# Products of a constant tile in TensorE's waits, and gates alternated with scores, in a two-layer decoder step

## What was changed

A tile `WARM` of 128 x 256 ones is set by VectorE at the start. `keep(b, n)` issues n products of it (128 x 128 as weights, 256 columns) into a bank that has been claimed for what comes next and that the next product writes from scratch, so their results are never read. Calls of it stand in front of waits: 13 ahead of the first input, 3 ahead of two of the turned S5 inputs, 7 around the turns ahead of the gates, 3 ahead of the retention norm's variance; in each layer 1, 1, 2, 2 and 2 in norm, router, dispatch and the first expert pair, 3 or 5 ahead of the second norm's scale, 2 ahead of the odd projections; 5 ahead of the recurrence, 4 in each of its first two blocks ahead of the chunk states, 2 ahead of the probabilities of 7 of the 8 heads; 12 in the samples' attention, 2 behind it, and 5 ahead of the output rows. The claim of the bank moves ahead of the wait with them; at two places of `beside` that would claim a bank themselves, the bank that took the products is passed on. In the even layer the four projections of the gates are issued one behind each head's scores instead of all after them, the wait for the gates' weights moves ahead of the scores, and VectorE makes the samples' retention sum before the product of the gates instead of after it.

```diff
@@ -250,6 +250,7 @@
         S = sb("scratch", [P, SCRATCH])
+        WARM = sb("warm", [P, 2 * P])
         banks = [ctx.enter_context(nc.psum_tensor(f"bank{i}", [P, 512], F32)) for i in range(8)]
@@ -640,9 +641,10 @@
 
-            def latents_turned(c0, r, name):
-
-                b = W.claim()
+            def latents_turned(c0, r, name, b=None):
+
+                if b is None:
+                    b = W.claim()
                 for k in range(2):
@@ -686,10 +688,12 @@
 
-            def probs_turned(h):
-
+            def probs_turned(h, b=None):
+
+                if b is None:
+                    b = W.claim()
+                    keep(b, 2)
                 pe.wait_ge(ev("p_ready"), 3 * h + 3)
-                b = W.claim()
                 for j, (j0, rj) in enumerate(PT):
@@ -719,12 +723,12 @@
 
-            def beside(tt, k=None):
+            def beside(tt, k=None, b=None):
 
...
                     if part_ == 0 and 0 < h <= MH:
-                        probs_turned(h - 1)
+                        probs_turned(h - 1, b)
                     if part_ == 0 and h < MH:
@@ -778,18 +782,20 @@
                 elif k == 13:
-                    latents_turned(NPR, NB, "cs8")
+                    latents_turned(NPR, NB, "cs8", b)
                 elif k == 14:
...
             pe.wait_ge(a_free, A.n)
+            held = W.claim()
+            keep(held, 5)
             pe.wait_ge(ev("wkv_in"), 1)
...
                 for src in (ATF, BLF, KLF, XV):
-                    b = W.claim()
+                    b = held if tt == 0 and src is ATF else W.claim()
                     for m in range(4):
@@ -884,6 +890,9 @@
                     pe.matmul(q, VTK[:r, hs], RKT[:r, h % 2, h // 2, 0:r], start=False, stop=True, skip_group_check=True)
+                spare = W.claim() if tt < 2 else None
+                if tt < 2:
+                    keep(spare, 4)
                 until("gc")
@@ -893,7 +902,7 @@
                     close(V, ins, "state")
-                    beside(tt)
+                    beside(tt, None, spare if c == 0 else None)
                     for h in range(WH):
@@ -901,7 +910,7 @@
                         ins.then_inc(y_full, 1)
-                    beside(tt, 13 + c)
+                    beside(tt, 13 + c, spare if c == 0 else None)
             until("state")
@@ -946,9 +955,11 @@
 
-                pe.wait_ge(ev("ps_exp"), 2 * g + 2)
                 for half in range(2):
                     b = V.claim()
+                    if half == 0:
+                        keep(b, 3)
+                        pe.wait_ge(ev("ps_exp"), 2 * g + 2)
                     for i in range(4):
@@ -957,8 +968,9 @@
 
+                b = V.claim()
+                keep(b, 3)
                 until(f"pc{g}")
-                b = V.claim()
                 for pg in range(-1, NPG):
@@ -987,14 +999,16 @@
             sample_values(1)
+            b = V.claim()
+            keep(b, 1)
             until("o81")
-            b = V.claim()
             for k in range(2):
...
             close(V, ins, "olt")
+            b = V.claim()
+            keep(b, 1)
             until("olt")
-            b = V.claim()
             for h in range(MH):
@@ -1004,12 +1018,14 @@
 
+            first = V.claim()
+            keep(first, 5)
             for h in range(2):
...
                 for t, (c0, r) in enumerate(TT):
-                    b = V.claim()
+                    b = first if h == t == 0 else V.claim()
                     for i in range(4):
@@ -1651,6 +1667,11 @@
 
+            def keep(b, n):
+
+                for _ in range(n):
+                    pe.matmul(b[:, 0:2 * P], WARM[:, 0:P], WARM[:, :], start=True, stop=True)
+
             def slot(n):
@@ -1662,6 +1683,10 @@
                     b = V.claim()
+                    if m == 0:
+                        pe.wait_ge(dve_step, 1)
+                        keep(b, 13)
+                        pe.wait_ge(ev("x_in"), 16 * len(x_loads))
                     for t, (c0, r) in enumerate(r_of):
@@ -1673,10 +1698,13 @@
 
-            def project(n, m2, width, src, kt, ring, name, ready=None):
-
-                b = ring.claim()
+            def project(n, m2, width, src, kt, ring, name, ready=None, b=None):
+
+                if b is None:
+                    b = ring.claim()
                 w = slot_view(n, kt, width)
+                if ready:
+                    keep(b, 2)
                 for k in range(kt):
@@ -1684,7 +1712,6 @@
 
-            pe.wait_ge(ev("x_in"), 16 * len(x_loads))
             to_fm(XTOK, "x_fm", tiles=KD)
@@ -1734,8 +1761,10 @@
             for q in range(4):
+                b = A.claim()
+                if q > 1:
+                    keep(b, 4 - q)
                 pe.wait_ge(ev("ucq_ready"), q + 1)
-                b = A.claim()
                 for i in range(8):
@@ -1832,29 +1861,33 @@
             until("y_chunk")
+            glu0 = A.claim()
             for m in range(4):
...
                 close(V, ins, "y_fm")
+                if m % 2 == 1:
+                    keep(glu0, 1)
             for t, (c0, r) in enumerate(TT):
+                keep(glu0, 1)
                 b = V.claim()
...
 
+            keep(glu0, 2)
+            slot(S_GLU)
             for h in range(RH):
...
                                        start=True, stop=True), f"scr{h}")
-
-            slot(S_GLU)
-            pe.wait_ge(ev("z_ready"), 1)
-            for m in range(4):
-                project(S_GLU, m, 512, ZF, 4, A, "glu")
+                if h == 0:
+                    pe.wait_ge(ev("z_ready"), 1)
+                project(S_GLU, h, 512, ZF, 4, A, "glu", b=glu0 if h == 0 else None)
             used(S_GLU, A)
@@ -1897,10 +1930,11 @@
 
-            def spread_scale(c):
-
+            def spread_scale(c, n):
+
+                b = V.claim()
+                keep(b, n)
                 pe.wait_ge(ev("ln_scaled"), (KD + 1) * c + 1)
-                b = V.claim()
                 close(V, pe.matmul(b[:, 0:NT], cst("ones"), LSF, start=True, stop=True), "ln_scale")
@@ -2026,10 +2061,11 @@
                 close(A, ins, f"lg{l}")
-                spread_scale(2 * l)
-
+                spread_scale(2 * l, 1)
+
+                b = V.claim()
+                keep(b, 1)
                 pe.wait_ge(ev("lg_scaled"), 2 * l + 2)
-                b = V.claim()
                 for t in range(3):
@@ -2063,8 +2100,10 @@
                     if half == 0:
+                        xg[q] = [V.claim()]
+                        keep(xg[q][0], 2)
                         pe.wait_ge(ev("dispatch_ready"), 3 * l + 1)
-                        xg[q] = [V.claim() for c in range(4)]
+                        xg[q] += [V.claim() for c in range(3)]
                     f = slice(P * half, P * half + P)
@@ -2130,9 +2169,12 @@
                     w = [slot_view(n + j, 2, D) for j in range(2)]
-                    until(f"ht{l}")
                     for h in range(2):
                         b = G.claim()
+                        if h == 0:
+                            if q == 0:
+                                keep(b, 2)
+                            until(f"ht{l}")
                         for f in range(2):
@@ -2202,16 +2244,17 @@
                     close(V, ins, "prev")
-                spread_scale(2 * l + 1)
+                spread_scale(2 * l + 1, 3 if l == 0 else 5)
 
             out_and_moe(0, S_EVO)
-            odd_pe(pe, ln_tile, V, A, close, until, slot, used, to_fm, project, fm_sums, out_and_moe)
+            odd_pe(pe, ln_tile, keep, V, A, close, until, slot, used, to_fm, project, fm_sums, out_and_moe)
 
...
             s = Steps(dve, dve_step)
+            s.mark(dve.memset(WARM[:, :], 1.0), dve_step)
 
@@ -2423,11 +2466,11 @@
 
+            dve.wait_ge(ev("read_out"), 1)
+            s.do(dve.tensor_reduce(PARTO, TOUT.rearrange("p d v -> p v d"), AX.X, ALU.add), ev("parto_ready"))
             until("glu")
...
 
-            dve.wait_ge(ev("read_out"), 1)
-            s.do(dve.tensor_reduce(PARTO, TOUT.rearrange("p d v -> p v d"), AX.X, ALU.add), ev("parto_ready"))
             b = V.take()
```

More of the change, by code:

```diff
@@ L535, in program, with odd_pe @@
         ]
-        def odd_pe(pe, ln_tile, V, A, close, until, slot, used, to_fm, project, fm_sums, out_and_moe):
+        def odd_pe(pe, ln_tile, keep, V, A, close, until, slot, used, to_fm, project, fm_sums, out_and_moe):
             def block_of(i):
```

## What the kernel has to compute

```python
def trunk(x, pos, n_lead, ret0, s5re0, s5im0, wkv0, shift0, past, P):
    for layer in range(DEPTH):                      # DEPTH = 2, D_MODEL = 1024
        ...
            mix, S, h_re, h_im = even_mixer(x, pos, n_lead, ret0[i], s5re0[i], s5im0[i], P, i)
        ...
            mix, S, sh, c, kr = odd_mixer(x, pos, wkv0[i], shift0[i], past_c, past_kr, P, i)
        ...
        x = layer_norm(DN_ALPHA * x + mix.astype(x.dtype), P['ln1_g'][layer], P['ln1_b'][layer])
        x = layer_norm(DN_ALPHA * x + hier_moe(x, P, layer).astype(x.dtype), P['ln2_g'][layer], P['ln2_b'][layer])

def s5_layer(u, h_re0, h_im0, P, i):                # in even_mixer
    ...
    z = jax.nn.gelu(y)
    out = z * jax.nn.sigmoid(z @ P['s5_w_glu'][i] + P['s5_b_glu'][i])

def wkv7(r, w, k, v, a, b, S0):                     # in odd_mixer, one step per token
    def step(S, inp):
        r_t, w_t, k_t, v_t, a_t, b_t = inp
        sa = jnp.einsum('bhij,bhj->bhi', S, a_t)
        S = S * w_t[:, :, None, :] + sa[..., None] * b_t[:, :, None, :] + v_t[..., None] * k_t[:, :, None, :]
        return S, jnp.einsum('bhij,bhj->bhi', S, r_t)

def mla_block(q_lat, q_rope, q_pos, c, kr, k_pos):  # in odd_mixer, 8 heads
    s = jnp.einsum('bqhc,bkc->bhqk', q_lat, c) + jnp.einsum('bqhr,bkr->bhqk', q_rope, kr)
    s = jnp.where(k_pos[None, None, None, :] <= q_pos[None, None, :, None], s.astype(jnp.float32) * MLA_SCALE, -jnp.inf)
    return jnp.einsum('bhqk,bkc->bqhc', jax.nn.softmax(s, axis=-1), c)

def hier_moe(x, P, l):                              # 4 groups of 4 experts, 2 experts of one group per token
    ...
    comb = jnp.sum(jax.nn.one_hot(eid, N_EXPERTS, dtype=jnp.float32) * wf[..., None], 1)
    h = jax.nn.silu(jnp.einsum('nd,edf->nef', xf, P['moe_w_gate'][l])) * jnp.einsum('nd,edf->nef', xf, P['moe_w_up'][l])
    y = jnp.einsum('nef,efd->nd', h * comb[..., None].astype(h.dtype), P['moe_w_down'][l])
```

## Where the time went without the edit

| | us |
|---|---|
| median of 3 runs | 932.35 (931.98 to 936.43) |
| the profiled execution's own time | 935.67 |
| its span | 934.0 |
| TensorE busy with products (8,560) | 850.6, 91% |
| its weight loads (overlap with products) | 610.3, 65% |
| VectorE busy | 439.4, 47% |
| ScalarE busy | 242.4, 26% |
| GpSimd busy | 165.1, 18% |
| chain that ended last | TensorE 76%, VectorE 12%, DMA 4%, ScalarE 3% |

### Its profile

One profiled execution on the slowest core, in us unless ns is written; L12 is line 12 of the kernel. 1 busy time (PEld: TensorE's weight loads), 2 busy tenths in 40 slices (PEclk: granted clock), 3 DMA queues, 4 the chain that ended last, 5 costly groups with the idle time before them and its releaser, 6 DMA issues.

```text
span 934.0 us, 20593 instructions
## 1 busy us (share of the span) xinstructions
PE 850.6 (91%) x8560; PEld 610.3 (65%) x8560; DVE 439.4 (47%) x945; ACT 242.4 (26%) x520; POOL 165.1 (18%) x217
## 2 busy tenths in 40 slices
PE   5999999999899998999889889898998989999994
PEld 3787777667466665877765766667765766556663
DVE  3599853755124245046834342424544363142435
ACT  1034122133111114154433322121570052111113
POOL 5106033001400001000039940002710004100000
PEclk9999978998999998999999776856897988999997
DMA  9763901255999995432010230002626366999911
GB/s 256 260 196 58 187 12 59 84 197 187 412 416 416 418 324 160 141 110 70 1 19 3 73 101 4 3 1 73 201 80 225 101 248 226 418 416 418 415 41 47
DMA packets 79835, 165.25 MB, mean 177 GB/s; under 512 B 19809, under 2 KB 58136, under 8 KB 70850
## 3 DMA queue, kind: packets, MB, share of 16 engines
q1 hardware_dynamic: 68348, 149.43, 44.9%
q0 software_dynamic: 6624, 14.06, 5.1%
q10 hardware_dynamic: 4768, 0.41, 0.5%
HBM read 155.70 MB, written 6.99 MB: 174 GB/s over the span
## 4 chain that ended last, share of the span: by engine, by line
PE 76%; DVE 12%; DMA 4%; ACT 3%; issue 2%; SPq 2%; DVEq 0%; ACTq 0%
PE bank L1683 12%; PE bank L2108 11%; PE bank L1979 7%; PE bank L2152 6%; PE bank L2140 6%; PE bank L829 3%; DVE scratch L2226 3%; PE bank L683 2%; DMA weight_slots<-in_moe_w_gate 2%; DMA scratch<-in_moe_w_up 2%; PE bank L933 1%; SPq L2923 1%; PE bank L707 1%; PE bank L2097 1%; PE bank L2075 1%
## 5 line engine op out<-in xcount | busy, mean ns | idle before, releaser
L2685 ACT ACTIVATE scratch<-bank 128x280 f32<-128x280 f32 (+6 forms) x125 | 58.3, 472 | 407.0 <-PE bank L2140 105.5
L1683 PE MATMUL bank<-x_fm,weight_slots 128*128 128x280 f32 x576 | 143.4, 411 | 2.7 <-ACT x_fm L2783 1.3
L1683 PEld LDWEIGHTS bank<-x_fm,weight_slots 128*128 128x128 f32 x576 | 112.3, 196 | 31.7 <-issue 3.5
L2108 PE MATMUL bank<-weight_slots,scratch 128*64 128x256 f32 x672 | 94.7, 386 | 2.0 <-DMA weight_slots<-in_moe_w_gate 1.9
L2226 DVE TENSOR_TENSOR scratch<-bank,scratch 128x256 f32<-128x256 f32 x16 | 6.8, 425 | 157.6 <-PE bank L2108 157.6
L2108 PEld LDWEIGHTS bank<-weight_slots,scratch 128*64 128x64 f32 x672 | 60.1, 139 | 26.8 <-issue 6.0
L1979 PE MATMUL bank<-scratch,weight_slots 128*128 128x280 f32 x256 | 67.0, 422 | 0.0
L2152 PE MATMUL bank<-scratch 128*128 128x280 f32 x256 | 66.6, 406 | 0.0
L2226 DVE TENSOR_TENSOR scratch<-scratch 128x128 f32<-128x128 f32 (+13 forms) x74 | 50.8, 698 | 31.6 <-ACT scratch L2685 29.6
L1979 PEld LDWEIGHTS bank<-scratch,weight_slots 128*128 128x128 f32 x256 | 50.9, 201 | 14.9 <-issue 1.3
L2108 PE MATMUL bank<-scratch 128*64 128x256 f32 x352 | 56.9, 379 | 0.9 <-DMA scratch<-in_moe_w_up 0.9
(11 more groups left out here) (449 smaller groups left out, 1283.8 us busy)
## 6 DMA issues: line engine op xcount, KB each, us to landing
weight_slots<-in_moe_w_down SPq DMA_DIRECT2D x24, 1024.0 KB, 13.7
weight_slots<-in_moe_w_up SPq DMA_DIRECT2D x22, 1024.0 KB, 12.1
weight_slots<-in_moe_w_gate SPq DMA_DIRECT2D x20, 1024.0 KB, 15.2
scratch<-in_moe_w_gate SPq DMA_DIRECT2D x12, 1024.0 KB, 10.6
scratch<-in_moe_w_up SPq DMA_DIRECT2D x10, 1024.0 KB, 12.5
weight_slots<-in_od_w_in SPq DMA_DIRECT2D x9, 1024.0 KB, 6.8
weight_slots<-in_ev_w_in SPq DMA_DIRECT2D x8, 1024.0 KB, 14.8
scratch<-in_moe_w_down SPq DMA_DIRECT2D x8, 1024.0 KB, 15.4
```

What stands on the lines that cost most here:

```text
L1683: ins = pe.matmul(b[:, 0:NT], w[:, k, P * m2:P * m2 + P], src[:, k, :], start=(k == 0), stop=(k == kt - 1))
L2108: ins = pe.matmul(b[CAP * j:CAP * j + CAP, 0:DE], XG[:, q % 2, k, CAP * j:CAP * j + CAP], w[j][:, k, :], start=(k == 0), stop=(k == KD - 1))
L2685: return act.activation(dst, b[:rows, 0:width], f, **kw).then_inc(ring.free, 1)
```

## Expected

TensorE, busy nearly all the time but at a clock low after idle time, was taken to set the end. Gains of 14 (recurrence), 6 (norms, routers, samples, tail) and 1 (gates) less 5 us cost: net 16, 916 us, range 900 to 931.

## Measured

Run time went down by 3.5%.

| | before | after |
|---|---|---|
| median, us | 932.23 (931.98 to 936.43, 4 runs) | 904.11 (893.06 to 911.51, 4 runs) |
| ratio after/before | | 0.9649 (95%: 0.9553 to 0.9744) |
| span of the profiled execution | 934.0 | 909.8 |
| mean granted clock of that execution | 0.905 | 0.96 |

The change makes the kernel faster by about 3.5% by the ratio, which is 33 us. The ratio leaves out runs that lie more than 1.5% above the fastest of the same kernel (here that of 911.51 us), while the medians, over all four runs, are 28 us apart and the means 30 us. In a later series of 6 runs the same kernel had a median of 904.87 us and a ratio of 0.963 (0.9581 to 0.9678). The execution that was profiled is the slowest of its four (911.51 us), so the trace shows 24 us of the gain.

A forecast was written before the change was run, and what follows sets the result against it.

The forecast's parts named there:

- the added products keep TensorE's granted clock up: TensorE's waits: about 100 products, 39 us in all, fill mostly existing idle time, raising a clock that is low after idle time.
- about 64 us of it at the lower level could be reached: Recurrence: 64 of 84 us reachable, two thirds (42 us) raised; 21 us if all were TensorE's streaming, so 14 us gained.
- third of a us for each: Recurrence: 42 us raised from the lower level gives 14 us, as VectorE's and ScalarE's steps stay.
- a cost that was charged too low: All added products: about 13 of 100 end after their input came, costing 5 us.
- no product stands in the third token block: Recurrence: fills stand in the first two blocks, not the third, so about 64 of 84 us can be reached.
- the size of the rest: Norms, routers, samples and tail: some 35 us at the lower level, half raised, two thirds of it products, gives 6 us.
- the 84 that the forecast counted at the recurrence: Slices 22 to 27 (140 us), mean clock about 0.7: some 84 us ran at 1.2 instead of 2.4 GHz.
- the forecast's terms for that part, 6 and 1 less some 4 of cost: Outside the recurrence: 6 us from norms, routers, samples and tail, 1 us from reordered gates, less late fills' cost.
- The gates' new order: Gates' projections: the reordered gates give 1 us.
- The strongest way to the other side: Clock does not rise: the recurrence's 27 fills take 21 us against some 10 of waits, 943 us; slower 0.07.
- the forecast's 16: Whole kernel: net gain of 16 us, to 916 us; faster 0.86.

## Review

### Why the gain was twice what was predicted

**The main cause is as forecast: the added products keep TensorE's granted clock up.** With none of them, all else of the change in place, the kernel took 935.23 us and its ratio to the kernel before was 0.9993 (0.9956 to 1.003); with all of them 904.11 us and 0.9649 (0.9553 to 0.9744). The mean clock of the profiled execution rose from 0.905 to 0.96, that is from 177 to 73 us at the lower level, and the products that compute something took 48 to 53 us less of TensorE's time for the same work.

**The recurrence was sized right, in part by chance.** The forecast said that about 64 us of it at the lower level could be reached, that two thirds of them, 42 us, would be raised, and that this gives 14 us, some 12 less its part of the cost. With the added products there alone the kernel was 15 us faster by the ratio (0.9838, 0.9763 to 0.9914), 13 by the medians, and the stretch took 192.2 us instead of 202.7. But by the traces 53 us were raised, 96 before and 43 after. At the forecast's third of a us for each that would be 18 us, so that the net came out near 12 may also owe something to a cost that was charged too low (below). That no product stands in the third token block held too: in the changed kernel the clock was 0.50 for all of the 20 us from 620 to 640, where that block lies.

**The step that failed is the size of the rest.** The forecast put "some 35 us at the lower level" in norms, routers, samples and tail, half of it raised, worth 6 us. The windows show 81 us there before (44 ahead of the recurrence at a mean clock of 0.95, 37 behind it at 0.93) and 30 after: 51 raised instead of 17. The page before allowed this to be seen: a mean clock of 0.905 over 934 us is 177 us at the lower level, 93 more than the 84 that the forecast counted at the recurrence. A stretch of 17 us in the even layer was left out of the estimate altogether. It lies in the S5 output, as the windows of the kernel before show (PE is the first busy figure, the clock the third from the end):

```profile
128.00:132.00 4.00, 2.99 (x31) 2.85 (x30) 3.72 (x12) 0.00 (x0) 0.77 (x2) 0.64 0.08 14
132.00:136.00 4.00, 4.00 (x15) 2.70 (x14) 3.54 (x8) 1.14 (x1) 2.67 (x5) 0.50 0.13 21
136.00:140.00 4.00, 4.00 (x15) 2.77 (x14) 1.82 (x6) 0.00 (x0) 3.76 (x2) 0.50 0.00 0
140.00:144.00 4.00, 4.00 (x12) 2.91 (x11) 0.91 (x3) 0.00 (x0) 4.00 (x1) 0.50 0.00 0
```

In the changed kernel the work of this part is at clock 0.50 for 7 us in one traced execution and not at all in the other. With the added products outside the recurrence alone the kernel was 11 us faster (ratio 0.9881, 0.9806 to 0.9957; 8 us by the medians), where the forecast's terms for that part, 6 and 1 less some 4 of cost, give 3.

**The cost of the products was probably charged too low.** The forecast took 13 of the 98 to end after the input had come and charged 5 us. In the trace of the changed kernel 36 of the 98 are followed by no wait of even 0.05 us, so more than a third may have held TensorE up, and a late product costs 0.43 us at the full clock (groups of 1, 2 and 3 last 0.60, 1.03 and 1.46 us). No run measured the cost by itself; it is inside the measured 11 and 15 us. An estimate: from the 30 later runs of the kernel before to the 14 runs with all products, the mean of the us at the lower level falls by 104 (169 to 65) and the mean time by 30 us. At 0.34 to 0.44 us for each us at the lower level (fitted lines over the 30 and over the 14 runs) those 104 us are worth 35 to 46 us, so the products took 5 to 16 us. The forecast's third of a us for each us raised is near the 0.34.

**The gates' new order gave nothing that shows**, where 1 us was forecast: with the old order and all products the ratio was 0.963 (0.9547 to 0.9712), an interval too wide to see 1 us.

**The strongest way to the other side, that the clock does not rise for these products (943 us), did not happen, but with shorter products the gain is nearly gone.** The same 98 products with 16 columns instead of 256 gave 0.4% (931.71 us, ratio 0.9959, 0.9928 to 0.9991).

**What stays open.** The two parts alone sum to 26 us by their ratios and the whole gives 33 to 35 (23 and 30 by the means of all runs); the intervals are too wide to say whether one part helps the other. So of the 17 us by which the forecast's 16 fell short of 33, 8 lie outside the recurrence, 3 in it, and the other 6 are not placed. The two traces of the changed kernel have spans of 908.6 and 909.8 us and so show 25 and 24 us; the rest of the gain is seen in the mean clocks of the other executions alone (0.974 in that of 893.06 us), not stretch by stretch.

### What to carry to other kernels

Multiply 2(1 - clock) by the length over the whole span, stretch by stretch, before you size a change to the clock: here the mean of 0.905 meant 177 us at the lower level, and an estimate from the stretches that caught the eye found 119 (84 at the recurrence and 35 elsewhere). Where TensorE waits for 1 to 3 us at a time between dense stretches, products of data at hand can give back more than they delay: with 256 columns each they did here, with 16 nearly nothing was left. Where a transfer ends a wait soon behind the place, products can be expected to gain little: the 13 at the start gained nothing in the traces, though no run left them out alone.

### What the runs showed of the hardware that was not expected

**The first work runs at the lower level although the clock column says 1.00.** In the kernel before the projections' products between 18 and 23 us took 688 ns, and the same ones between 24 and 31 us took 399 ns; the windows say 1.00 for both, as the clock's records begin only at the first change, at 23.3 us here. The mean of 0.905 and the 177 us therefore leave out the slow work from the first product at 10.5 us up to there. The Trainium skill, "TensorE: Matmul & The Clock Gate", section "Part 1: The HAM clock gate", says that the throttled state is the default and activity releases it. These durations agree with that. The rows are of the kernel before from 18 to 23 us and from 24 to 31 us, and of the changed kernel from 18 to 27 us (instructions, busy us, mean ns, idle us):

```profile
L1683 PE MATMUL bank<-x_fm,weight_slots 128*128 128x280 f32 x11 | 5.5, 688 | 0.6 <-DVE x_fm L2223 0.6
...
L1683 PE MATMUL bank<-x_fm,weight_slots 128*128 128x280 f32 x31 | 7.5, 399 | 0.0
...
L1711 PE MATMUL bank<-x_fm,weight_slots 128*128 128x280 f32 x39 | 9.4, 399 | 0.0
```

In the changed kernel the 13 products ahead of the first input bring these to 399 ns from the start, and TensorE is 4.7 us ahead at 27 us. All of it is lost again: it then waits 3.0 us for a transfer, works on at the lower clock until 34.7 us, and the next projections end at 61.6 us, against 61.5 before. In the four traces of kernels with the 13 products at 256 columns they end at 60.0 to 61.8 us, in the three without them at 60.4 to 61.6, so the start's products bought nothing that shows.

**The changed kernel's time varies more than that of the kernel before.** Its ten runs span 893 to 912 us, 2.1%, where the 30 runs of the kernel before in the later series span 929 to 943, 1.6%; the standard deviation is 3.5 us over those 30 and 7.2 us over the 14 runs with all products. The time goes with the us at the lower level (0.44 us for each), which falls on other places in each of the two traced executions. The same section of the Trainium skill says that the chip's watch over TensorE's activity runs freely and does not restart with a kernel. The two traces of one kernel, 4.7 us apart ahead of the recurrence and 3.5 us the other way in it, agree with that, and nothing here tested it.
